# Values in two token tiles, the last four tokens mixed apart on GpSimd, four mixing banks and a ring of five

**Profile.** The page is one execution under the profiler, slowest core; times in us unless marked ns, Lnnn a source line. Parts: engine busy times, 40 slices in busy tenths (PEclk is TensorE's granted clock), DMA queues, the critical chain, the costliest instruction groups (busy, mean ns, idle before and its releaser), DMA issues. The chain is left out here.

```text
span 477.1 us, 7996 instructions; the slowest of 8 cores (476.0 to 477.1 us)
## 1 busy us (share of the span) xinstructions
PE 461.4 (97%) x2868; PEld 388.6 (81%) x2868; DVE 382.7 (80%) x636; ACT 311.6 (65%) x549; POOL 203.6 (43%) x207
## 2 busy tenths in 40 slices
PE   7899999999999999999999999999999999999995
PEld 7789999999999999999999899994754454555562
DVE  3776769778477899999999976687885788898992
ACT  4755668776345788878787655347652887777870
POOL 0645400555132124656555542145200177777880
PEclk9999999999999999999999999999999999999998
DMA  7899997543697888665666586765554899999980
GB/s 227 291 294 319 224 287 234 191 148 134 167 338 245 243 268 245 207 246 190 222 221 196 203 273 212 231 209 179 166 188 133 259 324 338 336 327 320 335 273 25
DMA packets 34747, 112.90 MB, mean 237 GB/s; under 512 B 3657, under 2 KB 8185, under 8 KB 34707
## 3 DMA queue, kind: packets, MB, share of 16 engines
q1 hardware_dynamic: 32352, 110.30, 71.1%
q10 hardware_dynamic: 2227, 2.03, 2.3%
q0 software_dynamic: 128, 0.05, 0.0%
HBM read 110.92 MB, written 1.45 MB: 236 GB/s over the span
## 5 line engine op out<-in xcount | busy, mean ns | idle before, releaser
L849 DVE TENSOR_TENSOR w_l<-raw_a,w_h 128x1024 fp32r<-128x1024 f32 x127 | 157.5, 1259 | 28.0 <-ACT w_h L592 27.4
L1246 PE MATMUL ps<-hn_s,w_h 128*128 128x392 f32 x480 | 142.5, 366 | 0.4
L592 ACT ACTIVATE w_h<-raw_a 128x1024 fp32r<-128x1024 f32 x127 | 130.5, 1048 | 6.6 <-PE ps L1247 2.6
L1247 PE MATMUL ps<-hn_s,w_l 128*128 128x196 f32 x480 | 121.1, 252 | 0.0
L1247 PEld LDWEIGHTS ps<-hn_s,w_l 128*128 128x128 f32 x480 | 91.7, 191 | 0.0
L1246 PEld LDWEIGHTS ps<-hn_s,w_h 128*128 128x128 f32 x480 | 90.1, 188 | 1.7 <-issue 1.4
L1246 PE MATMUL ps<-act_s,w_h 128*128 128x392 f32 x304 | 89.2, 365 | 1.0 <-DVE w_l L849 0.6
L1247 PE MATMUL ps<-act_s,w_l 128*128 128x196 f32 x304 | 76.7, 252 | 0.0
L849 DVE TENSOR_TENSOR w_l<-raw_b,w_h 128x1024 fp32r<-128x1024 f32 x54 | 66.2, 1248 | 11.2 <-ACT w_h L592 11.1
L522 POOL TENSOR_TENSOR ff_p<-ff_c 128x196 f32<-128x196 f32 x22 | 37.4, 1699 | 56.5 <-ACT ff_c L692 56.5
L1246 PEld LDWEIGHTS ps<-act_s,w_h 128*128 128x128 f32 x304 | 57.1, 188 | 2.1 <-DVE w_l L849 1.1
(11 more groups left out here) (184 smaller groups left out, 798.7 us busy)
## 6 DMA issues: line engine op xcount, KB each, us to landing
raw_a<-stream SPq DMA_DIRECT2D x136, 512.0 KB, 6.3
raw_b<-stream SPq DMA_DIRECT2D x64, 512.0 KB, 6.2
mix_w<-ws_t SPq DMA_DIRECT2D x4, 528.0 KB, 8.0
mix_b<-b_s SPq DMA_DIRECT2D x4, 392.0 KB, 8.9
rel_lines<-line_sb ACTq DMA_DIRECT2D x1, 1138.5 KB, 14.7
h<-x_t SPq DMA_DIRECT2D x2, 520.0 KB, 6.1
bias<-rel_lines ACTq DMA_DIRECT2D x1, 845.2 KB
out<-h SPq DMA_DIRECT2D x2, 138.0 KB
```

What stands on the lines that cost most here:

```text
L592: act.activation(halves(c)[0], raw(c), ACT.Copy).then_inc(hi_split, 1)
L849: dve.tensor_tensor(halves(c)[1], raw(c), halves(c)[0].bitcast(F32), ALU.subtract)\
L1246: pe.matmul(both, stat_h, mov, start=start, stop=False)
L1247: return pe.matmul(both[:, 0], stat_l, mov_h, start=False, stop=stop)
```

**Timings so far.**

| | before |
|---|---|
| median of 3 runs | 479.42 us (479.33 to 479.86) |
| the profiled execution | 479.11 us |
| its span, slowest core | 477.1 us (cores 476.0 to 477.1) |
| TensorE matmuls busy | 461.4 us, 97% |
| TensorE weight loads busy | 388.6 us, 81% |
| VectorE busy | 382.7 us, 80% |
| ScalarE busy | 311.6 us, 65% |
| GpSimd busy | 203.6 us, 43% |
| DMA | 112.90 MB, mean 237 GB/s |

**Reference program.**

```python
SGU_WIDTH = 2 * D_MODEL      # 2048, in 16 groups of 128
...
def rms_norm(x, gain):
    xf = x.astype(jnp.float32)
    y = xf * lax.rsqrt(jnp.mean(xf * xf, axis=-1, keepdims=True) + EPS)
    return (y * gain.astype(jnp.float32)).astype(x.dtype)
...
def sgu_mixer(h, w_in, v_gain, w_s, b_s, w_out):
    B, S, _ = h.shape
    nc = S // CHUNK                                  # CHUNK = 128 tokens
    z = jax.nn.gelu(h @ w_in, approximate=False)
    u, v = jnp.split(z, 2, axis=-1)
    v = rms_norm(v, v_gain).reshape(B, nc, CHUNK, SGU_GROUPS, SGU_GROUP_DIM)
    w_causal = jnp.tril(w_s)
    s = jnp.einsum('gts,bcsgd->bctgd', w_causal, v) + b_s.T[:, :, None]
    return (u * s.reshape(B, S, SGU_WIDTH)) @ w_out
...
def reference(x, ...):
    h = x
    for i in range(DEPTH):                           # DEPTH = 2
        j = i // N_MIXERS
        hn = rms_norm(h, mix_norm[i])
        if i % N_MIXERS == 0:
            h = h + sgu_mixer(hn, sgu_w_in[j], sgu_v_gain[j], sgu_w_s[j], sgu_b_s[j], sgu_w_out[j])
        else:
            h = h + swa_mixer(hn, attn_w_qkv[j], attn_q_gain[j], attn_k_gain[j], attn_sinks[j],
                              attn_w_o[j], rel_bias)
        h = h + conv_glu_ffn(rms_norm(h, ffn_norm[i]), ffn_w_up[i], ffn_conv_w[i], ffn_conv_b[i], ffn_w_down[i])
    return h
```

**Modification.** The values keep two token tiles, at tokens 0 and 128. The last four tokens of v stay with features on the partitions (`v_tail`): VectorE copies them aside and squares them, one matmul against ones sums the squares over the partitions, and GpSimd raises the mean to the power -1/2, scales the four tokens, multiplies them with the 4x4 corner of the mixing weights (a new input, `ws_tail`, sent by DMA) and adds the result to the bias tile `mix_b`. The mixing matmuls are two per group, 128 and 132 columns wide. They use four PSUM banks instead of three, and the mixed groups `sg_s` a ring of five instead of three. The clearing of a strip of `mix_w` is gone.

```diff
@@ -67,28 +67,29 @@
 SUMS = 7
 
 
-V_TILES = (0, P, XW - P)
-
-
-NORM_TILES = (V_TILES, (0, WIN - P), (0, P, Q0))
-NORM_ROWS = {0: ((0, 0, P, 0), (1, P, 2 * P, 0), (2, 2 * P, XW, 2 * P - V_TILES[2])),
+V_TILES = (0, P)
+TAIL = XW - 2 * P
+
+
+NORM_TILES = ((0, P, XW - P), (0, WIN - P), (0, P, Q0))
+NORM_ROWS = {0: ((0, 0, P, 0), (1, P, 2 * P, 0), (2, 2 * P, XW, P - TAIL)),
              1: ((0, 0, P, 0), (1, P, WIN, 2 * P - WIN))}
 
-WS_1, WS_2, WS_0 = 0, WIN - LEAD, WIN - LEAD + 4
-WS_COLS = WS_0 + P
-WS_WIDE = WS_0 + WIN
-WS_PARTS = ((0, 0, WS_0), (1, LEAD, WS_1), (2, WIN - 4, WS_2))
+WS_0, WS_1 = 0, P
+WS_COLS = WS_1 + WIN - LEAD
+WS_PARTS = ((0, 0, P, WS_0), (1, LEAD, WIN, WS_1))
 LATE = 4
 MIX_AFTER = (8, 11, 14, 17)
 U_RING = 7
 MIX_TURNS = [[], [], [], [], [0], [1], [2, 3], [4, 5], [6], [7], [8, 9], [10], [11], [12, 13], [14], [15]]
-MIX_BANKS = (4, 5, 6)
+MIX_BANKS = (5, 6, 7, 4)
+MIXED = 5
 OUT_BANKS, DN_BANKS = (1, 6, 7), (6, 7, 4)
 PAIR_BANKS = (2, 4, 0)
 
 V_BANKS = (0, 1, 5, 6) + tuple((g + 1) % 2 for g in range(4, GROUPS))
 WARM = 24
-TURNED_BANKS = ((2, 3, 4), (5, 6, 7))
+TURNED_BANKS = ((2, 3), (5, 6))
 
 FIRST_ADDS = 3
 
@@ -185,16 +188,20 @@
 
 
         gate_mem = ExitStack()
-        v_all = sb("v_all", [P, 3, GROUPS * P], F32, gate_mem)
+        v_all = sb("v_all", [P, 2, GROUPS * P], F32, gate_mem)
+        v_tail = sb("v_tail", [P, GROUPS, TAIL], F32, gate_mem)
+        tail_sq = sb("tail_sq", [P, GROUPS, TAIL], F32, gate_mem)
+        tail_w = sb("tail_w", [P, TAIL, GROUPS, TAIL], F32, gate_mem)
+        tail_t = sb("tail_t", [P, TAIL, GROUPS, TAIL], F32, gate_mem)
         sg_v = sb("sg_v", [P, 2, XW], F32, gate_mem)
         sg_g = sb("sg_g", [P, 2, XW], F32, gate_mem)
-        v_sq = sb("v_sq", [P, 3, 4], F32, gate_mem)
-        mix_w = sb("mix_w", [P, GROUPS, WS_WIDE], F32, gate_mem)
+        v_sq = sb("v_sq", [P, 2, 4], F32, gate_mem)
+        mix_w = sb("mix_w", [P, GROUPS, WS_COLS], F32, gate_mem)
         mix_b = sb("mix_b", [P, GROUPS, WIN], F32, gate_mem)
         causal = sb("causal", [P, WS_COLS], F32, gate_mem)
         sg_u = sb("sg_u", [P, U_RING, WIN], F32, gate_mem)
         sg_t = sb("sg_t", [P, 2, WIN], F32, gate_mem)
-        sg_s = sb("sg_s", [P, 3, WIN], F32, gate_mem)
+        sg_s = sb("sg_s", [P, MIXED, WIN], F32, gate_mem)
         rel_sb = sb("rel_sb", [BUCKETS, HEADS], F32, gate_mem)
         onehot_sb = sb("onehot_sb", [BUCKETS, LINE], F32, gate_mem)
         masked_sb = sb("masked_sb", [HEADS, LINE], F32, gate_mem)
@@ -413,6 +430,7 @@
                 if c == 4:
                     sp.dma_start(colp[:, PC_CONV:], cols[:, PC_CONV:]).then_inc(params_landed, 16)
                     sp.dma_start(rowp[:], rows).then_inc(rows_landed, 16)
+                    sp.dma_start(tail_w[:], ws_tail).then_inc(tail_landed, 16)
                 if c in MIX_AFTER:
 
                     i = MIX_AFTER.index(c)
@@ -463,6 +481,33 @@
                 pool.wait_ge(mean_ready, n + 1)
                 pool.tensor_tensor(r_col[:, n, 0:t], mean[:, n, 0:t], half_neg[:, 0:t], ALU.pow).then_inc(r_ready, 1)
 
+            def mix_tail():
+
+                pool.wait_ge(tail_root, 1)
+                pool.tensor_tensor(v_tail[:], v_tail[:], r_tail[:].unsqueeze(1).broadcast_to([P, GROUPS, TAIL]), ALU.mult)\
+                    .then_inc(tail_scaled, 1)
+                pool.wait_ge(tail_scaled, 1)
+                pool.wait_ge(params_landed, 16)
+                pool.tensor_tensor(v_tail[:], v_tail[:], colp[:, PC_VG:PC_VG + GROUPS].unsqueeze(2)
+                                  .broadcast_to([P, GROUPS, TAIL]), ALU.mult).then_inc(tail_scaled, 1)
+                pool.wait_ge(tail_scaled, 2)
+                pool.wait_ge(tail_landed, 16)
+                for j in range(TAIL):
+                    pool.tensor_tensor(tail_t[:, j, :, j:], tail_w[:, j, :, j:], v_tail[:, :, j:j + 1]
+                                      .broadcast_to([P, GROUPS, TAIL - j]), ALU.mult).then_inc(tail_mixed, 1)
+                for j in range(1, TAIL):
+                    pool.wait_ge(tail_mixed, j + 1)
+                    if j > 1:
+                        pool.wait_ge(tail_joined, j - 1)
+                    pool.tensor_tensor(tail_t[:, 0, :, j:], tail_t[:, 0, :, j:], tail_t[:, j, :, j:], ALU.add)\
+                        .then_inc(tail_joined, 1)
+                pool.wait_ge(tail_joined, TAIL - 1)
+                for i in range(len(MIX_AFTER)):
+                    four = slice(4 * i, 4 * i + 4)
+                    pool.wait_ge(b_landed[i], 16)
+                    pool.tensor_tensor(mix_b[:, four, WIN - TAIL:], mix_b[:, four, WIN - TAIL:], tail_t[:, 0, four, :],
+                                      ALU.add).then_inc(tail_placed, 1)
+
             pool.memset(ones[:], 1.0).then_inc(consts_ready, 1)
             pool.memset(ident[:], 0.0).then_inc(consts_ready, 1)
             pool.memset(causal[:], 1.0).then_inc(consts_ready, 1)
@@ -475,29 +520,31 @@
             pool.dma_start(masked_sb[:], masked).then_inc(rel_landed, 16)
             root(0)
 
-            for at, width, first in ((WS_0, P, LEAD), (WS_1, WIN - LEAD, 0), (WS_2, 4, P - 4)):
+            for at, width, first in ((WS_0, P, LEAD), (WS_1, WIN - LEAD, 0)):
                 part = causal[:, at:at + width]
                 pool.affine_select(out=part, in_=part, compare_op=ALU.is_ge, fill=0.0, base=first,
                                    pattern=[[1, width]], channel_multiplier=-1).then_inc(causal_cut, 1)
-            pool.memset(mix_w[:, :, WS_COLS:], 0.0).then_inc(mix_padded, 1)
-            pool.wait_ge(causal_cut, 3)
+            pool.wait_ge(causal_cut, 2)
             for g in range(GROUPS):
                 pool.wait_ge(ws_landed[g // 4], 16)
                 w = mix_w[:, g, 0:WS_COLS]
                 pool.tensor_tensor(w, w, causal[:], ALU.mult).then_inc(mix_cut, 1)
             pool.wait_ge(vmean_ready, 1)
-            pool.tensor_tensor(r_v[:, 0:3], v_mean[:, 1, 0:3], half_neg[:, 0:3], ALU.pow).then_inc(rv_ready, 1)
+            pool.tensor_tensor(r_v[:, 0:2], v_mean[:, 1, 0:2], half_neg[:, 0:2], ALU.pow).then_inc(rv_ready, 1)
+            pool.wait_ge(tail_mean_ready, 1)
+            pool.tensor_tensor(r_tail[:], tail_mean[:, 1, :], half_neg[:, 0:TAIL], ALU.pow).then_inc(tail_root, 1)
+            mix_tail()
 
             def gate(g):
 
                 pool.wait_ge(mix_added, g + 1)
                 pool.wait_ge(u_gelu, g + 1)
-                pool.tensor_tensor(sg_s[:, g % 3, :], sg_s[:, g % 3, :], sg_u[:, g % U_RING, :], ALU.mult)\
+                pool.tensor_tensor(sg_s[:, g % MIXED, :], sg_s[:, g % MIXED, :], sg_u[:, g % U_RING, :], ALU.mult)\
                     .then_inc(gated, 1)
 
             def gate_lo(g):
                 pool.wait_ge(gated_hi, g + 1)
-                pool.tensor_tensor(act_l[:, g, :], sg_s[:, g % 3, :], act_h[:, g, :].bitcast(F32), ALU.subtract)\
+                pool.tensor_tensor(act_l[:, g, :], sg_s[:, g % MIXED, :], act_h[:, g, :].bitcast(F32), ALU.subtract)\
                     .then_inc(gated_lo, 1)
 
             for g in range(GROUPS):
@@ -618,13 +665,13 @@
             def square_values(j):
                 act.wait_ge(v_turned, 4 * j + 4)
                 if j >= 1:
-                    act.wait_ge(v_squared, 3 * j)
-                for t in range(3):
+                    act.wait_ge(v_squared, 2 * j)
+                for t in range(2):
                     act.activation(junk[:, t, :], ps[:, TURNED_BANKS[j % 2][t], :], ACT.Square,
                                    accum_out=v_sq[:, t, j:j + 1]).then_inc(v_squared, 1)
 
             def root_values(n):
-                j, t = n // 3, n % 3
+                j, t = n // 2, n % 2
                 if n == 0:
                     act.wait_ge(rv_ready, 1)
                 act.wait_ge(v_placed, n + 1)
@@ -647,7 +694,7 @@
 
             def gate_hi(g):
                 act.wait_ge(gated, g + 1)
-                act.activation(act_h[:, g, :], sg_s[:, g % 3, :], ACT.Copy).then_inc(gated_hi, 1)
+                act.activation(act_h[:, g, :], sg_s[:, g % MIXED, :], ACT.Copy).then_inc(gated_hi, 1)
 
             def gelu(g):
                 act.wait_ge(u_scaled, g + 1)
@@ -660,7 +707,7 @@
                 if g >= 2:
                     act.wait_ge(main_free, G_U + g - 1)
                 act.activation(sg_t[:, g % 2, :], ps[:, (g + 1) % 4, WIN:2 * WIN], ACT.Copy).then_inc(u_copied, 1)
-                if 1 <= g <= 12:
+                if 1 <= g <= 8:
                     root_values(g - 1)
                 advance(C_U + g + 2)
                 gelu(g)
@@ -924,17 +971,21 @@
                 dve.scalar_tensor_tensor(out=qk_gain[:], in0=gain(PC_QK), scalar=HD ** -0.5, in1=gain(PC_QK + 1),
                                          op0=ALU.mult, op1=ALU.mult).then_inc(gains_ready, 1)
 
-            def place_values(j, tiles=range(3)):
+            def place_values(j, tiles=range(2)):
                 for t in tiles:
```

(97 more changed lines are left out.)

**Predicted.** The prediction took TensorE to bound the kernel where the change acts. Its terms, 1.7 for transposes plus 5.4 for mixing less 0.2 for a new matmul, gave 6.9 us less; it forecast 472.8 us, range 470.8 to 476.5.

**Outcome.** Change in run time: -1.1%.

The kernel after takes 473.91 us, median of 4 runs (473.30 to 474.77), against 479.53 us, median of 4 (479.33 to 479.86). The ratio is 0.9887, 95% interval 0.9875 to 0.9899: 5.6 us less. Because one late core sets the time of a run, the median span of the eight cores of the profiled execution is given as well, called the median core. That is 476.7 us before and 470.4 us after.

What follows compares the result with a forecast made beforehand.

Steps and rivals of the forecast that it cites:

- TensorE bounds both stages: From 90 to 110 us TensorE is busy for all 20.00 us at full clock; work removed there leaves the end.
- A transpose costs 0.107 us, sixteen make 1.7 us: Value transposes on TensorE: one costs 0.107 us, and the sixteen that go save 1.7 us.
- The mixing saves 5.4 us and the new small matmul takes 0.2: TensorE's mixing groups fall from 0.78 to 0.44 us, sixteen times, 5.4 us less; an added 64-column matmul costs about 0.2 us.
- The work moved to GpSimd and VectorE stays off the path: VectorE's small copies and GpSimd's serial chain do not hold TensorE; nothing later changes, so the gain is kept.
- The serial chain of eleven small operations on GpSimd takes 5 us: Before the first mixed group is added: about 0.4 us per 64-column operation, about 5 us, from 74.1 to near 80 us.
- The rival that each such operation costs near 1.7 us: GpSimd's small operations delay the first sum some 17 us, VectorE and TensorE stall, 481.5 us; slower had chance 0.06.
- The four banks and the ring of five let TensorE run on: In the mixing, they let TensorE continue for some U tiles of 2.25 us should VectorE wait for GpSimd's chain.
- The U tile was read there as 2.25 us: TensorE's time for one U tile, from the end of the first mixing row to the start of the next: 2.25 us.

**Why the prediction was right, and where it was wrong.**

The main cause of the gain is TensorE work that is gone from the two stages where TensorE sets the pace. The kernel went from 479.53 to 473.91 us. With the mixing matmuls put back at their old width and number, the other parts of the change staying, it took 477.17 us; with the sixteen transposes put back alone, the V stage was 1.5 us longer and the kernel took 475.40 us. The time came out 1.1 us above the forecast of 472.8 us. The terms of the forecast add up to 6.9 us less, which would be 472.5 us; it gives no term for the 0.3 us between.

- **TensorE bounds both stages: right.** It was busy for all of 90 to 110 us before, and what was taken from it came off the end. Nothing was lost later: the projection took 37.30 us before and 37.29 after.
- **A transpose costs 0.107 us, sixteen make 1.7 us: right.** The measured stage difference is 1.5 us.
- **The mixing saves 5.4 us and the new small matmul takes 0.2: right in size.** A group of mixing records went from 0.78 to 0.45 us. With the projection's wait placed later, the U stage was 5.20 us shorter than before, 44.82 against 50.02 us: 5.3 for the mixing, less about 0.1 for the small matmul.
- **The work moved to GpSimd and VectorE stays off the path: wrong by 1.6 us.** This is the step that failed. The prediction looked at the first group of the mix and at the slack that the four banks and the ring of five give there. The slack was enough at that place, VectorE waited 0.20 us. It did not look at the end of the stage, where the projection waits until VectorE has taken the second to last mixed group out of its bank (the sum). In the kernel before, that sum began 0.45 us ahead of TensorE's last mixing group; in the kernel after, it begins 1.38 us behind it, and TensorE stands 1.37 us. Placing this wait at the first use of the banks brought the median core from 470.4 to 468.8 us. Why VectorE is late there: the stage is shorter, its work did not shrink by as much, and its busy time from 90 to 110 us rose from 14.62 to 18.06 us. Part of this is its splits, the subtractions that make the low half of a weight chunk, which went from 1.23 to 1.47 us on average. Seven of them on each core, where it was one, now begin while GpSimd is still at work on a mixed group, and such a split is held until GpSimd is nearly done. It is not the new chain on GpSimd: with the chain left out, 1.06 to 1.30 us of the wait stayed. With the mixing matmuls back at the old size the wait was gone and a split took 1.28 us. No run took the held operations away alone. An estimate from the rows of core 1: between VectorE's last idle time, at 102.58 us, and the late sum, two splits and two scalings of a U tile run 1.5 us longer together than their shortest, so without that most of the 1.6 us would not be there.
- **A gain of 0.8 to 0.9 us was not in the sum.** The change also drops a clearing of 128x1088 zeros on GpSimd, which the prediction did not price. It had run beside three small VectorE operations, which took 1.61 us together and 0.71 without it, and TensorE had stood 0.92 us for them. Put back alone, it made them 1.53 us and the stage 0.8 us longer.
- **The serial chain of eleven small operations on GpSimd takes 5 us: undersized.** It took 6.7 us to the first sum, and 7.2 us with the three additions that followed. It cost little, as VectorE waited 0.20 us for it. The rival that each such operation costs near 1.7 us did not come: one took 0.2 to 1.2 us.
- **The four banks and the ring of five let TensorE run on: given a role that they did not have.** With three banks and a ring of three the new kernel took 473.57 us, the same. The U tile was read there as 2.25 us, from the end of one row to the start of the next; as rows overlap, the starts give 3.11 less the group's 0.78, so 2.33 us. Nothing hung on it.

The sum on one core (core 1): 1.5 for the transposes, 0.8 to 0.9 for the clearing, 5.2 for the mixing, less 1.6 for the new wait, makes 5.9 to 6.0 us of the 6.04 measured. The forecast of 6.9 us had one term too few on each side, a loss of 1.6 us and a gain of 0.8 to 0.9. That they cancel by half is luck, and the total came nearer than the working deserved. The two runs of the kernel after without a late core took 473.3 us, 6.2 less than the kernel before, near the sum; the other two, in which single cores are late, bring the medians to 5.6.

GpSimd does two operations for a mixed group there, the gate (its product with u) and a subtraction that makes its low part. A split that began while the subtraction had 0.54 us to go took 1.62 us where 1.23 is usual, and a gate that began inside that split ended 0.47 us behind it. The Trainium skill, page "SBUF — State Buffer", section "Who interferes with whom", says that a VectorE instruction with two inputs in SBUF contends with a GpSimd instruction that reads SBUF. The traces agree: splits and subtractions have two such inputs each. The same section says that VectorE in a 2-port mode and GpSimd exclude each other for a whole instruction, whoever issues first. The small diagonals fit that, though no row shows their mode: in the kernel before, the clearing ran from 23.53 to 24.52 us, and the last diagonal, of 0.22 us without it, took 1.11 us and ended at 24.56.

**What to carry to other kernels.**

When work is taken from the engine that sets the pace, read the margin of every wait at the end of the stage too, not only at its start: VectorE's sum began 0.45 us ahead of TensorE's last mixing group, and 1.4 us behind it once the stage was 3.6 us shorter. A wait that guards a buffer belongs at the first use of that buffer; here one wait moved by some matmuls gave another 1.6 us. Operations off the path, as a clearing or a subtraction on GpSimd, can still hold VectorE's operations that begin beside them, so count what they stretch and not only what waits for them. Here a shorter stage made seven splits of each core, not one, begin on such an operation.

**What the runs showed of the hardware that was not expected.**

From 82 us to the projection, where a split on VectorE and a gate or a subtraction on GpSimd overlap, the one that began later ends late. A split that began first kept its 1.21 to 1.23 us. A split that began second was longer by the rest of GpSimd's operation less 0.13 to 0.15 us, 64 times on the eight cores of the kernels before and after. A GpSimd operation that began second ended 0.44 to 0.48 us behind the split, also 64 times.

A GpSimd clearing of 0.99 us held up three VectorE operations of 0.71 us in all by 0.9 us, although they share no data and no semaphore. This was seen on all eight cores of the kernel before and of the kernel with the clearing put back, and on none of the eight cores of the kernel after.

Two of the four runs of the kernel after have two cores each that are 1 to 3 us late. Windows of the profiled execution, core 3, which is one of them (us, busy of PE, PEld, DVE, ACT, POOL, then TensorE's clock, DMA share, GB/s):

```profile
12.00:14.00 2.00, 2.00 (x18) 1.90 (x16) 1.03 (x3) 0.89 (x3) 0.00 (x0) 1.00 0.92 299
14.00:16.00 2.00, 0.19 (x2) 0.08 (x1) 1.23 (x1) 2.00 (x6) 0.69 (x1) 1.00 0.95 321
16.00:18.00 2.00, 2.00 (x13) 2.00 (x14) 1.17 (x1) 2.00 (x6) 1.71 (x3) 0.71 0.99 299
18.00:20.00 2.00, 2.00 (x11) 2.00 (x11) 1.79 (x4) 1.93 (x3) 2.00 (x3) 0.50 0.98 329
```

The first weights arrive from memory with the DMA engines at 0.92 to 0.99. On this core TensorE had almost nothing to do from 14 to 16 us (0.19 us busy), and then the granted clock fell to 0.50, that is 1.2 of 2.4 GHz. Core 1 had work for 1.48 us in that window and kept its full clock. The fourth value tile began at 23.96 us on core 3 and at 21.79 us on core 1, and the spans are 473.0 and 470.9 us, so the late start of core 3 set the time of this execution. Core 5, with a span of 472.1 us, began its fourth tile at 22.26 us, which explains only part of its lateness, and no trace shows the other of the two runs. The Trainium skill, page "TensorE: Matmul & The Clock Gate", Part 1, has a clock gate that grants half or full rate by how busy TensorE has been, and the rows agree.
